# Two post norms and one transposition without the filler matmuls beside them

## The edit

Four counts of filler matmuls become 0: those in the sum of squares (`WARM_SUM`), ahead of the spread factor (`WARM_COL`), ahead of the first projection after a post norm (`WARM_ROW`), and ahead of the transposed tokens (`WARM_TOKENS`). The 14 at the start (`WARM_START`) stay. The loops around them run zero times; in `square_sums` the wait for the weight unit stays, in `keep_warm` and `row_factors` it goes with the fillers.

```diff
-WARM_START, WARM_SUM, WARM_COL, WARM_ROW = 14, 2, 4, 10
-WARM_TOKENS = 15
+WARM_START, WARM_SUM, WARM_COL, WARM_ROW = 14, 0, 0, 0
+WARM_TOKENS = 0
 UNIT_BEHIND = {1: ("UP", 0), 2: ("AK", 0)}
 WARM_PROBS, WARM_OUT = {}, (0, 0, 0, 0)
```

## The computation

```python
def rms_norm(x, g):
    y = xf * lax.rsqrt(jnp.mean(xf * xf, axis=-1, keepdims=True) + EPS)
    return (y * g.astype(jnp.float32)).astype(x.dtype)

def reference(x, ...):                       # x: 1 x 1024 x 1024
    for layer in range(DEPTH):               # 2
        h = rms_norm(x, g_pre_mix[layer])
        if layer % N_MIXERS == 0:
            h = retention_mixer(h, ...)      # 4 heads, keys 256, values 512
        else:
            h = windowed_gqa_mixer(h, ...)   # 16 heads of 64, window 128
        x = x + rms_norm(h, g_post_mix[layer])
        h = squared_relu_mlp(rms_norm(x, g_pre_mlp[layer]), w_up[layer], w_down[layer])   # 1024 -> 4096 -> 1024
        x = x + rms_norm(h, g_post_mlp[layer])
    return x
```

## Baseline

| | |
|---|---|
| time, median of 3 runs | 982.41 us (981.46 to 983.24) |
| profiled execution, its own time | 974.65 us |
| its span, slowest core (core 0) | 972.8 us; all cores 968.4 to 972.8 |
| PE / PEld / DVE / ACT busy | 98% / 95% / 59% / 49% |
| granted TensorE clock, mean of each core | 0.996 to 1.000 |
| chain that ended last | PE 83%, DMA 7%, DVE 6%, ACT 4% |
| core 0, 600 to 700 us | PE busy 100.00 us, PEclk 1.00, DMA share 0.48 |
| core 0, 880 to 970 us | PE busy 84.67 us, PEclk 1.00, DMA share 0.89, 294 GB/s |

### One profiled run, no edit

How to read it: one execution, slowest core, us unless ns; L and a number is a source line. 1 busy time by engine, 2 the same in 40 slices (tenths; PEclk the granted TensorE clock), 3 DMA queues, 4 the chain that set the end, 5 groups by cost and what they waited for, 6 DMA issues and landing times.

```text
span 972.8 us, 13280 instructions; the slowest of 8 cores (968.4 to 972.8 us)
## 1 busy us (share of the span) xinstructions
PE 955.4 (98%) x5407; PEld 919.6 (95%) x5407; DVE 569.7 (59%) x798; ACT 480.4 (49%) x686; POOL 0.9 (0%) x8
## 2 busy tenths in 40 slices
PE   8999999999999999999999999999999999999997
PEld 8999999999999999999999999999999998778785
DVE  5965454654545565562578455654332457887886
ACT  5765442454524454352454455444221334779875
POOL 0000000000000000000000000000000000000000
PEclk9999999999999999999999999999999999999999
DMA  8533333244232353351430444446332347079995
GB/s 271 184 93 131 109 102 108 66 130 130 87 108 66 109 170 112 108 173 44 132 130 1 130 151 133 150 132 202 122 130 87 108 134 227 18 231 331 325 326 191
DMA packets 37788, 138.46 MB, mean 142 GB/s; under 512 B 4704, under 2 KB 4832, under 8 KB 37216
## 3 DMA queue, kind: packets, MB, share of 16 engines
q1 hardware_dynamic: 37440, 137.06, 44.1%
q10 hardware_dynamic: 288, 0.55, 0.2%
HBM read 137.07 MB, written 0.52 MB: 141 GB/s over the span
## 4 chain that ended last, share of the span: by engine, by line
PE 83%; DMA 7%; DVE 6%; ACT 4%; issue 0%; DVEq 0%; ACTq 0%; SPq 0%
PE bank L716 26%; PE bank L718 26%; PE bank L717 26%; DMA w_raw<-in_w_units 3%; DMA w_late<-in_w_units 2%; DVE w_cut_lo L1435 1%; DVE w_cut_lo L1436 1%; ACT h_rest_hi L1182 1%; DMA y<-in_x_win 1%; PE bank L1077 1%; ACT w_cut_hi L1171 1%; PE bank L870 1%; ACT s_t L1340 0%; PE bank L741 0%; PE bank L819 0%
## 5 line engine op out<-in xcount | busy, mean ns | idle before, releaser
L1435 DVE TENSOR_TENSOR w_cut_lo<-w_raw,w_cut_hi 128x1024 fp32r<-128x1024 f32 x127 | 154.9, 1225 | 99.9 <-ACT w_cut_hi L1171 99.7
L1171 ACT ACTIVATE w_cut_hi<-w_raw 128x1024 fp32r<-128x1024 f32 x127 | 132.7, 1051 | 51.5 <-PE bank L718 41.4
L716 PE MATMUL bank<-h_win_hi,w_cut_hi 128*128 128x384 f32 x224 | 75.9, 339 | 0.0
L717 PE MATMUL bank<-h_win_lo,w_cut_hi 128*128 128x384 f32 x224 | 75.4, 337 | 0.0
L718 PE MATMUL bank<-h_win_hi,w_cut_lo 128*128 128x384 f32 x224 | 75.4, 337 | 0.0
L716 PE MATMUL bank<-aT_hi,w_cut_hi 128*128 128x384 f32 x216 | 72.9, 337 | 0.0
L717 PE MATMUL bank<-aT_lo,w_cut_hi 128*128 128x384 f32 x216 | 72.8, 337 | 0.0
L718 PE MATMUL bank<-aT_hi,w_cut_lo 128*128 128x384 f32 x216 | 72.8, 337 | 0.0
L716 PE MATMUL bank<-hT_hi,w_cut_hi 128*128 128x384 f32 x180 | 60.9, 338 | 0.4 <-DVE hT_lo L1436 0.4
L718 PE MATMUL bank<-hT_hi,w_cut_lo 128*128 128x384 f32 x180 | 60.5, 336 | 0.0
L717 PE MATMUL bank<-hT_lo,w_cut_hi 128*128 128x384 f32 x180 | 60.5, 336 | 0.0
(11 more groups left out here) (366 smaller groups left out, 2637.3 us busy)
## 6 DMA issues: line engine op xcount, KB each, us to landing
w_raw<-in_w_units SPq DMA_DIRECT2D x167, 512.0 KB, 3.9
w_late<-in_w_units SPq DMA_DIRECT2D x45, 512.0 KB, 10.6
w_raw<-in_x_units SPq DMA_DIRECT2D x32, 512.0 KB, 3.8
x_rest_in<-in_x_rest SPq DMA_DIRECT2D x2, 1280.0 KB, 16.6
y<-in_x_win SPq DMA_DIRECT2D x4, 384.0 KB, 9.8
dist<-in_dist SPq DMA_DIRECT2D x1, 1536.0 KB, 22.5
x_res<-in_x_win SPq DMA_DIRECT2D x1, 1536.0 KB, 10.4
q_scale<-in_q_scale SPq DMA_DIRECT2D x1, 512.0 KB, 10.7
```

The lines of the kernel that those rows point to most:

```text
L716: pe.matmul(dst, stat[0], mov[0], start=first, stop=False)
L717: pe.matmul(dst, stat[0], mov[1], start=False, stop=False)
L1171: act.activation(unit(u, slice(None))[0], raw(u), ACT.Copy, scale=1.0 if scale is None else scale) \
L1435: return dve.tensor_tensor(dst, src, hi.bitcast(f32), ALU.subtract)
```

## Timing with the edit

New time over old: 1.0065, so slower.

The changed kernel took 988.36 us (median; 986.99 to 991.98) beside 982.45 us of the kernel before in the same measurement, +5.9 us between the medians. The ratio, worked out from all comparable executions and not from the two medians, is 1.0065 with a 95% interval of 1.005 to 1.0079, or +6.4 us. Executions in which the cores of a die ran at a much lower clock and took over 1.5% longer are left out of the comparisons.

A forecast was written before the change was run, and what follows sets the result against it. TensorE was taken to bound the kernel after both post norms, waiting for ScalarE and VectorE beside the edits; 1.6 + 1.4 + 0.5 - 0.3 = +3.2 us gave 985.6 us, 8 times in 10 between 982.4 and 988.8.

The forecast's parts named there:

- That the fillers cost next to nothing: In the waits at the three edited places: fillers lie inside idle time, so removing them frees only 0.3 us in all.
- That the clock would fall to 1.2 GHz in the waits and stay there into dense work: After both norms and at the tokens: 2.0 to 2.8 us idle lowers the clock; 3 to 4 us at half speed follow.
- The terms, 1.6 us for the first norm, 1.4 for the second, 0.5 for the tokens, less 0.3: Losses from half-speed matmuls behind each edited place, transfers hiding most at the tokens, less 0.3 us freed: +3.2 us.
- That nothing but the 1.2 GHz level would lengthen the changed kernel: Whole kernel: the +3.2 us sum counted only low-clock losses at the three places, less 0.3 us freed.
- The forecast sum: Whole kernel: 1.6 + 1.4 + 0.5 - 0.3 = +3.2 us, so 985.6 us; chance of slower 0.68.

## Review

### Why the prediction was right in direction and too small in size

**That the fillers cost next to nothing: right.** The prediction put 0.3 us on what their absence would free, because they lie in a wait for ScalarE and VectorE. In the second norm, where core 0 had its full clock with the fillers, the time from the sum of squares to the first projection was 5.39 us with them and 5.35 us without. Over both norms and all eight cores the waits changed by -0.2 and +0.2 us. Single cores differ more: on core 0 the wait of the first norm grew from 6.44 to 7.81 us, because the six factor matmuls themselves ran slowly (1.62 us against 0.86).

**That the clock would fall to 1.2 GHz in the waits and stay there into dense work: right.** This is the main cause of the slowdown. With nothing to do for 2.15 us ahead of the projections TensorE stands at a granted clock of 0.50 when they begin; 384-column matmuls then follow each other in 0.32 us, and a 5 us window holds 15 to 20 of them where the next one, at 0.96 to 1.00, holds 29 to 31. In executions with no stretch at 0.81, explained below, the whole change cost +3.8 us (979.13 against 975.36 us), the norms' fillers alone +3.8 (978.57 against 974.78), and putting only the ten fillers ahead of the projections back left +0.8 (975.56). So 3 of the 3.8 us hang on the clock at the first projection.

**The terms, 1.6 us for the first norm, 1.4 for the second, 0.5 for the tokens, less 0.3: near.** As a mean of eight cores the stretch behind the first norm's first projection grew by 1.30 us, the one behind the second by 1.28, and the last MLP by 0.77. The fillers ahead of the transposition alone cost +0.9 and +0.5 us in two measurements. The norms were put somewhat too low: 2.7 us of the sum are theirs, and without their fillers alone the kernel took 3.8 us more.

**That nothing but the 1.2 GHz level would lengthen the changed kernel: wrong, and this is the step that failed.** The forecast sum was +3.2 us; measured was +5.9 (988.36 against 982.45 us). The sum holds no term for another level of the clock, and no reason why it could be left out. It was read from a trace whose clock was 0.998, of an execution that took 974.65 us, and was added to times of 982.41 us; the gap of 7.8 us between the two stood in the table and was not asked about. Behind it is a third level, 0.81. In the unchanged kernel a pair of cores that stays there takes 104.7 us for the last MLP instead of 94 to 97, and the execution 982 instead of 975 us. In the trace of the changed kernel at 988.36 us all eight cores have windows at 0.81 to 0.88 between 810 and 820 us, behind the second norm, and all are at 0.81 again in the last MLP. Core 6, the slowest, beside the same core of the changed kernel in an execution without that level: it reached the first norm 6.2 us later (518.59 against 512.43), took 2.9 us more from the first norm's projections to the second norm (273.26 against 270.39), 1.4 more to the tokens (75.90 against 74.55) and 1.0 more in the last MLP (97.83 against 96.80). The first and largest of these lies ahead of every edited place, where the two kernels run the same instructions, so in this execution the missing fillers cannot have caused it.

**What stays open.** Of the 5.9 us, 3.8 are the 1.2 GHz level in dense work, measured with the third level absent. In executions that had one pair of cores at 0.81 the norms' fillers alone were worth 4.6 us (986.5 against 981.8, four executions against 17), so part of the rest may be the same cost on a core that is already late. The other 2.1 us fit more time at 0.81 in the changed kernel, as its trace has such windows behind two of the three edited places on all cores. That this is the change's doing was not shown: no trace exists of an execution of the kernel before that took 982 us in that measurement. For it speaks another chip, where all eight cores of the changed kernel, six of eight of the one without the first norm's fillers, and none of the unchanged one went to 0.81 behind the first norm. Against it speak the unchanged kernel on that chip, two cores of which went to 0.81 behind the second norm with its fillers in place, and the traces of the changed kernel and of the one without the norms' fillers on a further chip, where no core went to 0.81 behind a norm.

The Trainium skill, page "TensorE: Matmul & The Clock Gate", Part 1, names a peak-current limiter that takes a whole die to 13/16 of the clock once a third core of it runs dense matmuls, and holds it while the load lasts. The level agrees with the 0.81 here. The rest does not: in the unchanged kernel all eight cores were busy without a break from 540 to 785 us at 1.00, and later two cores of a die went to 0.81 while the other two stayed at 1.00. The measurement decides.

### What to carry to other kernels

Filler matmuls in a wait that TensorE has anyway cost nothing while the clock is full (5.39 against 5.35 us), and what they save is the start of the dense work behind it: without them it runs at 1.2 GHz, at 1.3 to 1.7 us for each norm here. The ones that matter are the last before the dense work; with those alone kept in the norms, 3.0 of 3.8 us came back. Before a sum of small terms is added to a measured time, compare the profiled execution's own time with the timed ones: a gap of 7.8 us is larger than any term, and says that the trace and the times are not of the same clock.

### What the runs showed of the hardware that was not expected

- A third level of TensorE's granted clock, 0.81, that the two cores of a pair enter together (0 and 1, 2 and 3, 4 and 5, 6 and 7), in the unchanged kernel with the other pair of the die at 1.00. A 60 us window holds 310 matmuls there instead of 348, 11% fewer, less than the 19% of the clock.
- Its frequency belongs to the occasion: on one chip 17 of 25 comparable executions of the kernel before had such a pair, and some 14 minutes later none of 13.
- The low level costs less than half the time it lasts: 0.32 us from one 384-column matmul to the next, against about 0.18 at full clock (1.98 us for ten of them, the overlap of the last one included).
- With the fillers in place the clock still fell in the first norm on five of eight cores in the trace of before (0.50 and 0.51 on two of them at 516 to 518 us). The fillers themselves, run slowly, then put the first projection 3.6 to 4.0 us behind the spread factor instead of 3.0; with only the ten ahead of the projections kept it was 4.62 us on two cores.
